# Twelve instead of eleven seven-product slots per pass in the two down projections

### What is the reference?

```python
f = jnp.square(jax.nn.relu(h @ w_ff1[l])) @ w_ff2[l]          # block 1
x = x + rmsnorm(f, norm_mlp_post[l])
...
m = rmsnorm_2(h, norm_mlp[l]) @ w_up[l]                         # block 2
h = h + jnp.square(jax.nn.relu(m)) @ w_down[l]
```

### What does the change do?

`SUMMED` gets twelve slots instead of eleven. Their distances were 3, 2, 3, 2, ... and become 3, 2, 2, 3, 2, 2, 3, 2, 2, 3, 2. The low parts of the sums of the weights move: those of t1 and t3 (1,024 columns) into `xs_t`, that of t2 (512 columns) to where t1's was; the block at 52120 that held two of them becomes half of the scratch for the sums themselves, which are now in two pieces. ScalarE rounds these sums in two instructions instead of one, with a count of four per slot instead of three.

```diff
@@ -205,10 +205,10 @@
         pair_x = [tuple(xs_t[:, 1024 * b + 512 * i:1024 * b + 512 * i + 512] for i in range(2)) for b in range(2)]
         quad_high, quad_low = xs_t[:, 2048:4096], xs_t[:, 4096:6144]
         xres_over = over("residual_over", 24576, KT * S)
-        sums_low_t = over("sums_low", 52120, 4 * S)
-        sums_w = {n: (t[:, 1792:3328], t[:, 3328:3840], sums_low_t) for n, t in (("ff2_1", mixh_t), ("ff2_2", xres_over))}
+        t13_low = xs_t[:, 7168:8192]
+        sums_w = {n: (t[:, 1792:3328], t13_low, t[:, 3328:3840]) for n, t in (("ff2_1", mixh_t), ("ff2_2", xres_over))}
         sums_x = {n: (t[:, 0:896], t[:, 896:1792]) for n, t in (("ff2_1", mixh_t), ("ff2_2", xres_over))}
-        sums_at = place("sums", 22528, 2048), region[:, 16384:18432]
+        sums_at = [(rinv, place("sums", 22528, 1024)), (region[:, 16384:17408], region[:, 17408:18432])]
         ytok, sq_out = R(6144, TT, D), R(10240, 4, D // 2)
         diag = rinv[:, S:2 * S].rearrange("p (t q) -> p t q", t=TT)
         ssq, var, phi, epsilon, ssq_a = (st[:, 2 * i:2 * i + 2] for i in range(5))
@@ -456,7 +456,7 @@
         WOUT_ITERS, FF2_ITERS = KT // BODY, FT // BODY
 
         PAIRS = FT // 2
-        SUMMED = (2, 5, 7, 10, 12, 15, 17, 20, 22, 25, 27)
+        SUMMED = (2, 5, 7, 9, 12, 14, 16, 19, 21, 23, 26, 28)
         PLAIN = tuple(r for r in range(PAIRS) if r not in SUMMED)
         SUMMED0, PLAIN0 = {"ff2_1": 0, "ff2_2": 2 * len(SUMMED)}, {"ff2_1": 0, "ff2_2": 2 * len(PLAIN)}
         BANK0 = {"ff2_1": 0, "ff2_2": 6}
@@ -820,7 +820,7 @@
 
 
                 k0, a0 = SPLIT0[name], ACC0[name]
-                th, t1_low, t32_low = sums_w[name]
+                th, t13_low, t2_low = sums_w[name]
                 sh, sl = sums_x[name]
 
                 def plain(h, r):
@@ -867,9 +867,9 @@
                     product(6, 6, quad_high, quad_low, 2).then_inc(quad_used, 1)
                     pe.wait_ge(sums_ready, 3 * s + 3)
                     pe.wait_ge(split_ready, 2 * k + 2)
-                    product(1, 3, th, t1_low, 0)
-                    product(3, 4, th, t32_low, 1, 0)
-                    product(2, 5, th, t32_low, 2, 1).then_inc(split_used, 1)
+                    product(1, 3, th, t13_low, 0)
+                    product(3, 4, th, t13_low, 1)
+                    product(2, 5, th, t2_low, 2, 0).then_inc(split_used, 1)
 
                 for h in range(2):
                     for r in range(PAIRS):
@@ -1675,7 +1675,8 @@
             def summed(name, h, r):
 
                 n, c = SLOT0[name] + PAIRS * h + r, summed_count(h, r)
-                s, scr, w = SUMMED0[name] + c, scratch_of(h, r), ring_slot(n)
+                s, w = SUMMED0[name] + c, ring_slot(n)
+                sums_a, sums_b = scratch_of(h, r)
                 th, sh = sums_w[name][0], sums_x[name][0]
                 if h == 0:
                     act.wait_ge(hidden_ready, HIDDEN_OF[name] + r // 2 + 1)
@@ -1692,8 +1693,9 @@
                     nc.scalar.activation(quad_high[:, a], w[:, a], ACT.Copy).then_inc(rounded, 1)
                 if c:
                     act.wait_ge(split_used, SPLIT0[name] + slot_before(c - 1, SUMMED) + 1)
-                nc.scalar.activation(sh[:, 384:896], scr[:, 1536:2048], ACT.Copy).then_inc(sums_rounded, 1)
-                nc.scalar.activation(th, scr[:, 0:1536], ACT.Copy).then_inc(sums_rounded, 1)
+                nc.scalar.activation(sh[:, 384:896], sums_b[:, 512:1024], ACT.Copy).then_inc(sums_rounded, 1)
+                nc.scalar.activation(th[:, 0:1024], sums_a, ACT.Copy).then_inc(sums_rounded, 1)
+                nc.scalar.activation(th[:, 1024:1536], sums_b[:, 0:512], ACT.Copy).then_inc(sums_rounded, 1)
 
             def first_product(name, passes):
 
@@ -2569,10 +2571,10 @@
 
                 def sums(h, r):
                     n, s = SLOT0[name] + PAIRS * h + r, SUMMED0[name] + summed_count(h, r)
-                    scr, w = scratch_of(h, r), ring_slot(n).rearrange("p (b c) -> p b c", c=512)
-                    t1, t2, t13 = scr[:, 0:512], scr[:, 1024:1536], scr[:, 0:1024].rearrange("p (b c) -> p b c", c=512)
-                    s1, s2, s4 = scr[:, 1536:1664], scr[:, 1792:1920], scr[:, 1920:2048]
-                    s13 = scr[:, 1536:1792].rearrange("p (b c) -> p b c", c=P)
+                    (sums_a, sums_b), w = scratch_of(h, r), ring_slot(n).rearrange("p (b c) -> p b c", c=512)
+                    t1, t2, t13 = sums_a[:, 0:512], sums_b[:, 0:512], sums_a.rearrange("p (b c) -> p b c", c=512)
+                    s1, s2, s4 = sums_b[:, 512:640], sums_b[:, 768:896], sums_b[:, 896:1024]
+                    s13 = sums_b[:, 512:768].rearrange("p (b c) -> p b c", c=P)
                     x = pair_of(r).rearrange("p (b c) -> p b c", c=P)
                     if h == 0:
                         dve.wait_ge(hidden_ready, HIDDEN_OF[name] + r // 2 + 1)
@@ -2597,16 +2599,17 @@
 
                 def summed(h, r):
                     n, k, s = SLOT0[name] + PAIRS * h + r, SPLIT0[name] + PAIRS * h + r, SUMMED0[name] + summed_count(h, r)
-                    scr = scratch_of(h, r)
-                    dve.wait_ge(sums_rounded, 3 * s + 1)
+                    sums_a, sums_b = scratch_of(h, r)
+                    dve.wait_ge(sums_rounded, 4 * s + 1)
                     V.tensor_tensor(sl[:, 0:384], pair_of(r, P, 384), sh[:, 0:384].bitcast(f32), ALU.subtract).then_inc(sums_ready, 1)
                     dve.wait_ge(rounded, 2 * k + 2)
                     V.tensor_tensor(quad_low, ring_slot(n), quad_high.bitcast(f32), ALU.subtract).then_inc(split_ready, 1)
-                    dve.wait_ge(sums_rounded, 3 * s + 2)
-                    V.tensor_tensor(sl[:, 384:896], scr[:, 1536:2048], sh[:, 384:896].bitcast(f32), ALU.subtract).then_inc(sums_ready, 1)
-                    dve.wait_ge(sums_rounded, 3 * s + 3)
-                    V.tensor_tensor(t1_low, scr[:, 0:512], th[:, 0:512].bitcast(f32), ALU.subtract).then_inc(sums_ready, 1)
-                    V.tensor_tensor(t32_low, scr[:, 512:1536], th[:, 512:1536].bitcast(f32), ALU.subtract).then_inc(split_ready, 1)
+                    dve.wait_ge(sums_rounded, 4 * s + 2)
+                    V.tensor_tensor(sl[:, 384:896], sums_b[:, 512:1024], sh[:, 384:896].bitcast(f32), ALU.subtract).then_inc(sums_ready, 1)
+                    dve.wait_ge(sums_rounded, 4 * s + 3)
+                    V.tensor_tensor(t13_low, sums_a, th[:, 0:1024].bitcast(f32), ALU.subtract).then_inc(sums_ready, 1)
+                    dve.wait_ge(sums_rounded, 4 * s + 4)
+                    V.tensor_tensor(t2_low, sums_b[:, 0:512], th[:, 1024:1536].bitcast(f32), ALU.subtract).then_inc(split_ready, 1)
 
                 last_summed, last_squared = up_ends
                 for h in range(2):
```

### What does the profiler show before the change?

The page is one execution under the profiler, slowest core; times in us unless marked ns, Lnnn a source line. Parts: engine busy times, 40 slices in busy tenths (PEclk is TensorE's granted clock), DMA queues, the critical chain, the costliest instruction groups (busy, mean ns, idle before and its releaser), DMA issues.

```text
span 2224.3 us, 32869 instructions
## 1 busy us (share of the span) xinstructions
PE 2201.4 (99%) x13144; PEld 1896.3 (85%) x13144; DVE 1612.3 (72%) x2012; ACT 1158.5 (52%) x1643; POOL 93.2 (4%) x66
## 2 busy tenths in 40 slices
PE   8999999999999999999999999999999999999998
PEld 8888988888888888888898988888888888888887
DVE  7878565665454599899886578747554547998997
ACT  6432565543434366566664466646434345665664
POOL 0553000000000000000000000000000000000000
PEclk9999999999999999999999999999999999999999
DMA  8464445465555666667654533355555555666663
GB/s 328 125 151 164 152 135 211 158 189 189 189 189 189 189 194 204 203 196 263 201 162 138 171 115 103 133 196 163 183 189 189 189 189 180 214 195 199 208 197 113
DMA packets 169923, 402.65 MB, mean 181 GB/s; under 512 B 15296, under 2 KB 30912, under 8 KB 165968
## 3 DMA queue, kind: packets, MB, share of 16 engines
q1 hardware_dynamic: 158496, 394.83, 55.1%
q10 hardware_dynamic: 11312, 6.22, 1.2%
HBM read 398.90 MB, written 2.13 MB: 180 GB/s over the span
## 4 chain that ended last, share of the span: by engine, by line
PE 95%; DVE 2%; ACT 1%; issue 0%; DMA 0%; SPq 0%; ACTq 0%; DVEq 0%
PE ps L768 21%; PE ps L773 11%; PE ps L840 7%; PE ps L841 7%; PE ps L842 7%; PE ps L657 5%; PE ps L855 3%; PE ps L854 3%; PE ps L856 3%; PE ps L665 3%; PE ps L666 3%; PE ps L667 3%; PE ps L1069 2%; PE ps L1071 2%; PE ps L1070 2%; PE ps L679 2%
## 5 line engine op out<-in xcount | busy, mean ns | idle before, releaser
L2482 DVE TENSOR_TENSOR w_low<-raw_weights,w_high 128x1024 fp32r<-128x1024 f32 (+1 forms) x403 | 474.3, 1215 | 422.4 <-ACT w_high L1572 418.9
L1572 ACT ACTIVATE w_high<-raw_weights 128x1024 fp32r<-128x1024 f32 (+1 forms) x378 | 377.3, 1046 | 408.4 <-PE ps L773 280.1
L768 PE MATMUL ps<-x_split,w_high 128*128 128x512 f32 x2048 | 494.1, 391 | 1.8 <-DVE x_split L2470 1.8
L768 PEld LDWEIGHTS ps<-x_split,w_high 128*128 128x128 f32 x2048 | 374.6, 188 | 74.2 <-issue 3.0
L773 PEld LDWEIGHTS ps<-x_split,w_low 128*128 128x128 f32 x2048 | 265.7, 191 | 12.1
L773 PE MATMUL ps<-x_split,w_low 128*128 128x256 f32 x2048 | 269.4, 282 | 0.0
L840 PE MATMUL ps<-w_high,x_split 128*128 128x512 f32 x672 | 262.7, 391 | 0.0
L841 PE MATMUL ps<-w_low,x_split 128*128 128x512 f32 x672 | 262.3, 390 | 0.0
L842 PE MATMUL ps<-w_high,x_split 128*128 128x512 f32 x672 | 261.4, 389 | 0.0
L2567 DVE TENSOR_TENSOR w_low<-raw_weights,w_high 128x1024 fp32r<-128x1024 f32 x168 | 197.8, 1219 | 1.1 <-ACT w_high L1673 1.0
L1673 ACT ACTIVATE w_high<-raw_weights 128x1024 fp32r<-128x1024 f32 x168 | 167.5, 1045 | 0.0
(11 more groups left out here) (378 smaller groups left out, 3658.9 us busy)
## 6 DMA issues: line engine op xcount, KB each, us to landing
raw_weights<-in_w_ff SPq DMA_DIRECT2D x128, 1024.0 KB, 5.4
raw_weights<-in_w_up SPq DMA_DIRECT2D x64, 1024.0 KB, 5.2
raw_weights<-in_w_down SPq DMA_DIRECT2D x64, 1024.0 KB, 5.5
raw_weights<-in_w_in SPq DMA_DIRECT2D x62, 1024.0 KB, 5.3
raw_weights<-in_w_out SPq DMA_DIRECT2D x32, 1024.0 KB, 4.9
raw_weights<-in_w_mem_kv SPq DMA_DIRECT2D x7, 1024.0 KB, 14.6
residual<-in_xT SPq DMA_DIRECT2D x2, 2048.0 KB, 14.0
region<-t_table ACTq DMA_DIRECT2D x1, 3072.0 KB, 18.9
```

The lines of the kernel that those rows point to most:

```text
L768: nc.tensor.matmul(hidden_ps(g)[:, c], w[:, P * c:P * c + P], xs[:, kt], start=(kt == 0), stop=False, skip_group_check=True)
L1572: nc.scalar.activation(split_slot(wh_t, k)[:, r], ring_slot(n)[:, r], ACT.Copy).then_inc(rounded, 1)
L2482: V.tensor_tensor(split_slot(wl_t, k)[:, r], ring_slot(n)[:, r], split_slot(wh_t, k)[:, r].bitcast(f32), ALU.subtract).then_inc(split_read ...
```

### How fast was the old version?

| | |
|---|---|
| time, median of 3 runs | 2226.63 us (2225.42 to 2226.7) |
| profiled execution, its time | 2226.14 us |
| profiled execution, its span | 2224.3 us |
| TensorE (PE) busy | 2201.4 us, 99% |
| VectorE (DVE) busy | 1612.3 us, 72% |
| ScalarE (ACT) busy | 1158.5 us, 52% |
| chain that ended last | PE 95%, DVE 2%, ACT 1% |
| 1900 to 1940 us, second down matrix | PE 40.00, DVE 38.51, ACT 23.94 us busy of 40 |
| 2060 to 2100 us, second down matrix | PE 40.00, DVE 38.31, ACT 23.11 us busy of 40 |
| mean time of one 512-column matmul (L840) | 391 ns |

### What did the forecast say?

The prediction took TensorE to be the limit in the down products, but only just, with VectorE late in second distances of two. 2226.6 - 2.7 + 10.4 = 2234.3 us; it predicted 2234 us, range 2225 to 2239.

### Did it help?

The kernel needs nearly the same time, 0.5% more.

| | before | after |
|---|---|---|
| time, median | 2225.39 us (6 runs, 2224.96 to 2226.7) | 2236.51 us (6 runs, 2236.17 to 2238.12) |
| ratio of the times | | 1.005, 95% interval 1.004 to 1.006 |
| profiled execution, time / span | 2226.14 / 2224.3 us | 2236.48 / 2234.7 us |
| PE / DVE / ACT busy | 2201.4 / 1612.3 / 1158.5 us | 2198.2 / 1632.0 / 1168.8 us |

The kernel became 11.1 us slower, though TensorE has 12 matmuls less to do. From the page of the kernel after: the engines' busy time, the chain that ended last, and the group of TensorE's line 840, the first matmul of each group of three in a plain slot (busy us, mean ns, then the idle time before them and what ended it).

A forecast was written before the change was run, and what follows sets the result against it.

The forecast's parts named there:

- TensorE saves 2.7 us by 12 matmuls: Down products: one plain slot per pass becomes a seven-product slot, three matmuls less in each of four passes, 12 x 0.228 us.
- A distance of two after a distance of two finds VectorE without a lead; the plain slot between comes late, 12 times: Down products, three times per pass: sums and plain slot ready at 1970.43, while TensorE wants the plain slot at 1969.56.
- Each stall costs 0.87 us, 10.4 us together: TensorE's stall at the plain slot in each second distance of two, 0.87 us, counted as 12 x 0.87 = 10.4 us.
- VectorE waits for ScalarE in the first distance of two, not in the second, and a distance of three restores its lead: Down products: 0.88 us wait over ScalarE's single buffers, none in the second distance; so neither growth nor relief of the stalls.
- The new places cost nothing: Low parts: three buffers become three others, and the split copy fits in ScalarE's idle time; 0 us.
- The way to the other side, that VectorE keeps its lead and TensorE never stalls: Down products: the 0.88 us wait shrinks, only the saved 2.7 us remain, 2223.9 us; no own chance, 0.09 for faster overall.

### Why was the prediction right in the main, and where its terms were off?

The kernel became 11.1 us slower, 2225.4 to 2236.5 us, and the main cause is that VectorE, which makes the low parts TensorE needs, is too slow where two distances of two follow each other, that is, where three seven-product slots have only one plain slot between each two (a pair, below). Twelve stalls of about 1.41 us cost 16.9 us; against that the saved matmuls give 2.7 us and the new places of the low parts 2.8 us. With eleven slots, as many as before, but three such pairs per pass, the kernel took 2239.4 us; with one pair per pass 2229.0 us; with none, in the same new places, 2222.5 us; and with twelve slots, three such pairs and 1.35 us less work for VectorE per seven-product slot 2220.4 us. The prediction of 2234 us named this cause.

- **TensorE saves 2.7 us by 12 matmuls.** Right: three pairs with twelve slots took 2236.5 us, with eleven 2239.4 us, a difference of 2.9 us.
- **A distance of two after a distance of two finds VectorE without a lead; the plain slot between comes late, 12 times.** Right. The trace after the change has these 12 stalls at the plain slot, each ended by its low weights, and besides them one of 0.17 us.
- **Each stall costs 0.87 us, 10.4 us together.** The mechanism was right and the size was off: against the new places alone the three pairs with eleven slots cost 2239.4 - 2222.5 = 16.9 us, 1.41 us each. The missing half microsecond shows in the rows of one stall. The prediction took the end of the first slot's block from a place where a plain slot follows on VectorE. In the pair the sums of the next seven-product slot follow, and begin 1954.83 - 1950.09 = 4.74 us after the start of the block's large subtraction, where the next instruction in the prediction's rows came 1964.47 - 1959.92 = 4.55 us after it: the sums wait for the block's own last result, 0.19 us. The trace of before had this already, one block earlier, where sums do follow: the large subtraction starts at 1947.79 and the sums at 1952.53, 4.74 us later. TensorE begins on the first slot at 1954.87, 4.78 us after the large subtraction's start and not 4.85, so VectorE's lead there is 0.04 instead of 0.30 us. The prediction took the start of VectorE's next instruction for the moment at which the plain slot is ready; the subtraction ends 0.08 us later (1960.87 and not 1960.79), and TensorE starts another 0.15 us after that (1961.02). And the first matmul after a stall holds up the next one by 0.30 us where 0.23 is the pace. 0.87 + 0.26 + 0.08 + 0.15 + 0.07 = 1.43 us; TensorE's slot, 4.76 us here and not 4.79, makes it 1.46 us for this stall.
- **VectorE waits for ScalarE in the first distance of two, not in the second, and a distance of three restores its lead.** Right, but for the one stall of 0.17 us, which comes in a first distance of two: in the rows of one pair the waits are 1.29 us (0.88 us before) and none. The wait belongs to the cause, because it uses up VectorE's lead ahead of the second distance. Whether a second set of the buffers that ScalarE waits for would take away the wait, and most of the stall with it, was not tried.
- **The new places cost nothing.** Wrong: they win 2.8 us. The places and the split rounding alone, at the old distances, took 2222.5 us against 2225.3 us; with the low part put back into the block at 52120 and all else kept it was 2226.0 us beside 2225.6 us. The fastest executions say the same: 2224.9 us before, 2222.1 us in the new places, 2224.9 us with the part put back. TensorE is slower when it reads that block. The prediction looked at the count of buffers, and passed over what the trace of before already showed: 395 ns instead of 389 for the matmuls that read it.
- **The way to the other side, that VectorE keeps its lead and TensorE never stalls,** did not come: a single pair per pass already cost 6.5 us, 1.6 us each.

The new sum is 2225.4 - 2.8 - 2.7 + 12 x 1.41 = 2236.8 us, against 2236.5 us measured. It is no independent check, because the 1.41 us come from a kernel that differs from the change by one slot per pass. That the predicted 2234.3 us came near is partly luck: the stalls were sized 6.5 us too small, while the gain of 2.8 us was missed and the sum began at 2226.6 us, the median of three runs, 1.2 us above that of six.

An edit with twelve slots at alternating distances (first slot 1, last slot 29) took 2236.4 us, with no stall in the middle of the pass that was looked at and some 15 us of loss in the first and last slots of the passes. Twelve slots without a loss were therefore not shown; that the distances and not the count make the loss of this change rests on the eleven-slot runs.

The Trainium skill, "Perfetto Trace Analysis", section "Per-engine timelines", says that the time in which a semaphore update reaches the other engines lies outside the window that the profile reports for an instruction. The trace agrees that there is such a gap: TensorE's weight load for the plain slot starts 0.11 us and its first matmul 0.15 us after the end that the profile gives for VectorE's subtraction. How much of this is the update's way no run shows.

### What carries over to other kernels?

Saving work on the engine that bounds a stage is worth something only while the engine that feeds it keeps its lead in the densest stretch; add up the feeder's time there, from start to start, and not over the pass. Here VectorE was busy for 38.5 of 40 us before the change and ahead by 0.3 us at the decisive slot; the change gave three saved matmuls per pass (0.68 us) for three stalls of 1.4 us. When a change bundles a new order with new places, time each alone: here one half was worth 2.8 us and was hidden by the loss of the other.

### What did the runs show of the hardware that was not expected?

TensorE's pace depends on which block it reads. With the granted clock at 1.00 the matmuls of 512 columns start every 0.227 us, and 0.23 to 0.24 us where one operand lies in the block at 52120; moving that operand was worth 2.8 us over 44 slots, and moving it back lost it. The slower starts go on for 13 matmuls, also over those that read other places. What it is about this block was not tried: it begins at word 52,120 of the 53,184 that the kernel places in a partition, and of the places used for these parts it is the only one that begins at a number of words that is no multiple of 16.

The Trainium skill, "TensorE: Matmul & The Clock Gate", section "Wait — 56ns, not 53.3ns?", gives 215.7 ns from start to start for back-to-back matmuls of 512 columns at the full clock. The traces here show 227 ns for these fp32 matmuls in the ordinary places, each with a weight load of its own, and the measurement decides.

In the profiled execution of the kernel before, the granted clock was 0.76 on the mean from 1380 to 1387 us, after small matmuls and a wait of 1.0 us for VectorE; some 17 matmuls of 256 columns then started every 0.21 us, the lower level of 1.2 GHz, instead of every 0.12 us. The execution of the new places alone had 1.00 in the same stretch of work, and took 5.80 us instead of 7.28 us from the first matmul after that wait to the next one of line 945: 1.5 us between these two spans that have nothing to do with the change. The execution with the low part put back had the dip too (0.76). It lies between the two down matrices, so the 670.0, 667.8 and 669.9 us given for these are free of it.
